# Kernel of a hybrid block on 8 cores: squares of the first tiles summed on TensorE block by block, the first h in two pieces, modulations turned by transposes

### Which function is being tuned?

```python
def rms_norm(x, g):
    xf = x.astype(jnp.float32)
    y = xf * lax.rsqrt(jnp.mean(xf * xf, axis=-1, keepdims=True) + EPS)
    return (y * g.astype(jnp.float32)).astype(x.dtype)

def ada_params(cond, w_ada, b_ada):
    mod = jax.nn.silu(cond) @ w_ada + b_ada
    shift, scale, gate = jnp.split(mod, 3, axis=-1)
    return shift[..., None, :], scale[..., None, :], gate[..., None, :]
...
        shift, scale, gate = ada_params(c, w_ada[layer], b_ada[layer])
        cshift, cscale, cgate = ada_params(c_ctx, w_ada[layer], b_ada[layer])
        h = rms_norm(x, norm_g[layer]) * (1.0 + scale) + shift
        hc = rms_norm(ctx, norm_g[layer]) * (1.0 + cscale) + cshift
        z = h @ w_in[layer]
        a_u, a_v, a_g, b_q, b_k, b_v, b_g = jnp.split(z, SPLIT_POINTS, axis=-1)
...
        out_a = chunk_sgu(a_u, a_v, a_g, sgu_norm_g[layer], w_spatial[layer], b_spatial[layer])
        out_b = neighborhood_attention(q, k, v, ck, cv, rpb[layer]).reshape(B, L, D_B) * jax.nn.silu(b_g)
        mix = jnp.concatenate([out_a, out_b], axis=-1) @ w_out[layer]
        new_x = x + gate * mix
```

### What does the change do?

- TensorE multiplies the squares of each block with ones as they come and sums them in PSUM: seven rounds of four tiles, the last for blocks 6 and 7, which VectorE adds. The adds of the other blocks go. VectorE squares the odd blocks, ScalarE the even ones. The warm-up products are cut from 36 calls to 18 + 3 + 6 + 1, set between the rounds, with 4 more behind them.
- Block 0 of h is made in two pieces of 256 tokens.
- Modulations are turned by transposes of 128x128, and VectorE sums the four quadrants. The matrix `pick` goes, and its factor 0.5 moves into the condition.
- Modulations 2 and 3 are summed apart, and the sums and turnings stand at other places among the products. Weight block 1 is loaded behind the modulation weights of block 1.
- GpSimd splits weight blocks 0 and 2. Left out of the diff are declarations of semaphores and the changes of index that follow from one fewer step in a count.

```diff
@@ -70,7 +70,7 @@
 B_MOD, QUADS = 4, 4
 B_SUMS, B_FIRST = (0, 1, 2, 3), 3
 B_RSTD = 4
-WARM_UP, WARM_ON = 36, 8
+WARM_UP, WARM_ON = {0: 18, 2: 3, 4: 6, 6: 1}, 7
 B_TURN = (1, 2, 3)
 FIRST_K, FIRST_V = (7, 5, 0, 1), (6, 2, 3)
 COL_BANKS, TOK_BANKS = (0, 1, 2, 3), (4, 5, 6, 7)
@@ -80,13 +80,14 @@
 
 
 HALF = KT // 2
-GROUPED = ((0,), (1,), (2, 3), (4, 5), (6, 7))
-SUM_AT = {0: 1, 1: 1, 3: 0, 5: 0}
+GROUPED = ((0,), (1,), (2,), (3,), (4, 5), (6, 7))
+SUMMING = {0: (2, 3), 1: (1, 3), 2: (0, 2), 3: (2, 4), 5: (0, 2)}
+PIECE = FIRST * P // 2
 STEPS = [[(k, c) for c in range(4)] for k in range(HALF)] + [[(k, c) for k in range(HALF, KT)] for c in range(4)]
 QUERY_TURNS = {0: (0, 1), 1: (2,), 3: (3,)}
 WEIGHTS_AT, BRANCHES_AT = (7, 10, 12, 15), (18, 20, 23, 26)
 POOL_WEIGHTS, POOL_BRANCHES, POOL_OUTPUTS = (11, 14, 16, 19), (22, 24, 27, 30), (18, 26)
-POOL_SPLITS = (*range(NKV + 2 * KT, NKV + 3 * KT), *range(NIN + HALF, NIN + KT))
+POOL_SPLITS = (0, 2, *range(NKV + 2 * KT, NKV + 3 * KT), *range(NIN + HALF, NIN + KT))
 
 
 def k_bank(t):
@@ -153,7 +154,7 @@
     cols = sb("cols_sb", [P, NCOL])
     gate_col = sb("gate_col", [P, KT])
     scale1 = sb("scale1", [P, KT])
-    cond_tanh, pick = sb("cond_tanh", [P, 2 * KT]), sb("pick", [P, 2])
+    cond_tanh, mod_sums = sb("cond_tanh", [P, 2 * KT]), sb("mod_sums", [P, 2, 2, 2])
     gq = sb("gq_scaled", [P, 1])
     a_col, b_col = (sb(n, [P, 2, KT]) for n in ("a_col", "b_col"))
     minus_half, ones = sb("minus_half", [P, 16]), sb("ones", [P, 2])
...
@@ -291,16 +295,16 @@
     def group_of(j):
         return next(i for i, group in enumerate(GROUPED) if j in group)
 
-    def mod_places(j):
-
-        at = 4 * GROUPED[group_of(j)].index(j)
-        return banks[:, B_MOD, at:at + 2], banks[:, B_MOD, at + 2:at + 4]
+    def mod_slots(i):
+
+        places = sorted(j % 3 for j in GROUPED[i])
+        return slice(places[0], places[-1] + 1, max(places[-1] - places[0], 1))
 
     late_loads = {BRING + 2 + k: NIN + HALF + k for k in range(HALF)} | {2 * H + 4 + k: NIN + KT + k for k in range(RAW)}
 
     def h_seq(t, half):
 
-        return KT + 2 * (t - FIRST) + half
+        return KT - 1 + 2 * (t - FIRST) + half
 
     def tokens_of(t):
         return GW if t == HALF_TILE else P
@@ -388,10 +392,9 @@
             for i in range(2, KT // 2):
                 load_first(i)
             load_mod(0)
-            for n in range(2):
-                load_w(n)
+            load_w(0)
             load_mod(1)
-            for n in range(2, 4):
+            for n in range(1, 4):
                 load_w(n)
             load_mod(2)
             for j in range(3, KT):
...
@@ -534,9 +537,17 @@
                     pool.wait_ge(qk_normed, i - 1)
                 nc.gpsimd.tensor_tensor(h_rstd[:, i % 2], h_meansq[:, i % 2], minus_half[:, 0:H], ALU.pow).then_inc(rooted, 1)
 
+            def split_w(n):
+                pool.wait_ge(w_hi, n + 1)
+                w = w_slot(n)
+                nc.gpsimd.tensor_tensor(w[:, 1, :], raw[n % RAW][:], w[:, 0, :].bitcast(F32), ALU.subtract
+                                        ).then_inc(w_split_pool, 1)
+
             pool.wait_ge(first_meaned, 1)
             nc.gpsimd.tensor_tensor(x_rstd[:, 0:FIRST], x_meansq[:, 0:FIRST], minus_half[:, 0:FIRST], ALU.pow
                                     ).then_inc(first_rooted, 1)
+            split_w(0)
+            split_w(2)
             for t in range(FIRST, FIRST + 2):
                 root_x(t)
             pool.wait_ge(ident_ready, 1)
@@ -548,15 +559,9 @@
                     root_x(t + 2)
                 root_heads(t)
 
-            def split_w(n):
-                pool.wait_ge(w_hi, n + 1)
-                w = w_slot(n)
-                nc.gpsimd.tensor_tensor(w[:, 1, :], raw[n % RAW][:], w[:, 0, :].bitcast(F32), ALU.subtract
-                                        ).then_inc(w_split_pool, 1)
-
             for t in range(OT):
                 root_heads(TILES + t)
-            for n in POOL_SPLITS[:KT]:
+            for n in POOL_SPLITS[2:KT + 2]:
                 split_w(n)
             for t in range(OT):
                 pool.wait_ge(va_meaned, t + 1)
@@ -647,12 +652,17 @@
                 for _ in range(count):
                     nc.tensor.matmul(banks[:, FIRST_K[0], 0:P], ident[:], ident[:], start=True, stop=True)
 
-            warm(WARM_UP)
-            pe.wait_ge(first_added, KT - 1)
-            for t in range(FIRST):
-                last = nc.tensor.matmul(banks[:, B_SUMS[t], 0:2], squares_T[:, 0, t * P:(t + 1) * P], ones[:],
-                                        start=True, stop=True)
+            for j in range(KT - 1):
+                warm(WARM_UP.get(j, 0))
+                if j < KT - 2:
+                    pe.wait_ge((even_squared, odd_squared)[j % 2], j // 2 + 1)
+                else:
+                    pe.wait_ge(last_added, 1)
+                for t in range(FIRST):
+                    last = nc.tensor.matmul(banks[:, B_SUMS[t], 0:2], squares_T[:, j, t * P:(t + 1) * P], ones[:],
+                                            start=(j == 0), stop=(j == KT - 2))
             last.then_inc(first_summed, 1)
+            warm(4)
 
             def sum_mods(i):
 
@@ -663,25 +673,18 @@
                     pe.wait_ge(cols_made, group[0])
                 for j in group:
                     pe.wait_ge(wmod_in[j % 3], 16 * (j // 3 + 1))
-                places = sorted(j % 3 for j in group)
-                slots = slice(places[0], places[-1] + 1, max(places[-1] - places[0], 1))
                 for k in range(KT):
                     rows = slice(k % QUADS * (P // QUADS), (k % QUADS + 1) * (P // QUADS))
                     last = nc.tensor.matmul(banks[rows, B_MOD, 0:2 * P * len(group)], cond_st[:, k, :],
-                                            w_mod[:, slots, k, :], start=(k < QUADS), stop=(k >= KT - QUADS))
+                                            w_mod[:, mod_slots(i), k, :], start=(k < QUADS), stop=(k >= KT - QUADS))
                 last.then_inc(mods_summed, 1)
 
             def turn_mods(i):
 
-                if i == 0:
-                    pe.wait_ge(pick_made, 1)
                 pe.wait_ge(mods_taken, i + 1)
-                places = sorted(j % 3 for j in GROUPED[i])
-                for j in GROUPED[i]:
-                    for s in range(2):
-                        at = (2 * places.index(j % 3) + s) * P
-                        last = nc.tensor.matmul(mod_places(j)[s], mod_part[i % 2][:, at:at + P], pick[:],
-                                                start=True, stop=True)
+                for s in range(2 * len(GROUPED[i])):
+                    at = slice(s * P, (s + 1) * P)
+                    last = nc.tensor.transpose(banks[:, B_MOD, at], mod_part[i % 2][:, at], ident[:])
                 last.then_inc(mods_turned, 1)
 
             sum_mods(0)
@@ -693,15 +696,19 @@
             turn_mods(0)
             warm(WARM_ON)
             for j in range(KT):
-                pe.wait_ge(h_split, j + 1)
+                if j:
+                    pe.wait_ge(h_split, j)
+                sum_at, turn_at = SUMMING.get(j, (None, None))
                 for weights, first_banks, done in ((w_a, FIRST_K, k_done), (w_b, FIRST_V, v_done)):
-                    pe.wait_ge(w_split, 2 * j + 1 + int(weights is w_b))
+                    pe.wait_ge(*split_count(2 * j + int(weights is w_b)))
                     for t, bank in enumerate(first_banks):
-                        if weights is w_a and j in SUM_AT:
-                            if t == SUM_AT[j]:
-                                sum_mods(group_of(j + 1))
-                            if t == SUM_AT[j] + 2:
-                                turn_mods(group_of(j + 1))
+                        place = t + FIRST * int(weights is w_b)
+                        if j == 0 and place in (0, 2):
+                            pe.wait_ge(piece_split, place // 2 + 1)
+                        if place == sum_at:
+                            sum_mods(group_of(j + 1))
+                        if place == turn_at:
+                            turn_mods(group_of(j + 1))
                         last = tile_product(t, bank, weights, j)
                         if j == KT - 1:
                             last.then_inc(done, 1)
@@ -989,14 +996,22 @@
 
             def square_first(j):
                 act.wait_ge(x_first_in[j // 2], 16)
-                nc.scalar.activation(squares_T[:, j], x_T[:, j], ACT.Square).then_inc(first_squared, 1)
+                nc.scalar.activation(squares_T[:, j], x_T[:, j], ACT.Square).then_inc(even_squared, 1)
 
             def take_first():
+                act.wait_ge(first_spread, 1)
                 nc.scalar.activation(rstd_bc[:], banks[:, B_FIRST], ACT.Copy).then_inc(first_taken, 1)
 
+            def round_piece(i):
+                at = slice(i * PIECE, (i + 1) * PIECE)
+                act.wait_ge(piece_scaled, i + 1)
+                act.wait_ge(cols_made, 1)
```

(149 more changed lines are left out.)

### Where does the old version spend its time?

One profiled execution on the slowest core, in us unless ns is written; L12 is line 12 of the kernel. 1 busy time (PEld: TensorE's weight loads), 2 busy tenths in 40 slices (PEclk: granted clock), 3 DMA queues, 4 the chain that ended last, 5 costly groups with the idle time before them and its releaser, 6 DMA issues.

```text
span 374.4 us, 6430 instructions; the slowest of 8 cores (369.4 to 374.4 us)
## 1 busy us (share of the span) xinstructions
PE 357.7 (96%) x2420; PEld 294.6 (79%) x2420; DVE 205.4 (55%) x454; ACT 169.5 (45%) x359; POOL 99.2 (26%) x95
## 2 busy tenths in 40 slices
PE   7889999999999999999999999999969979999996
PEld 7757668888888888888888888877858768778885
DVE  2565446885646623879325766543758766423422
ACT  3344325573445433526436713454668876512200
POOL 2100001341220220072350630008348969100000
PEclk9999999999999999999999999999999998999999
DMA  7998982369777277855539136314566972603022
GB/s 215 300 340 311 289 249 90 97 151 198 160 139 151 73 196 192 260 169 168 168 119 305 58 121 201 113 50 118 143 193 198 262 212 74 225 3 112 30 105 92
DMA packets 40543, 62.26 MB, mean 166 GB/s; under 512 B 17584, under 2 KB 22192, under 8 KB 39488
## 3 DMA queue, kind: packets, MB, share of 16 engines
q1 hardware_dynamic: 40512, 61.85, 56.6%
HBM read 57.29 MB, written 6.85 MB: 171 GB/s over the span
## 4 chain that ended last, share of the span: by engine, by line
PE 72%; issue 11%; POOL 8%; DMA 6%; SPq 1%; DVE 1%; ACT 0%; POOLq 0%; ACTq 0%
PE banks L317 20%; PE banks L318 20%; PE banks L319 20%; POOL bias L571 7%; DMA mod_blocks<-w_mod 6%; PE banks L880 2%; PE banks L715 2%; PE banks L670 2%; PE banks L630 2%; PE banks L857 1%; POOL w_a L554 1%; PE banks L820 1%; PE banks L683 1%; PE banks L843 1%; SPq L358 0%
## 5 line engine op out<-in xcount | busy, mean ns | idle before, releaser
L317 PE MATMUL banks<-act_hi,w_a 128*128 128x512 f32 x160 | 63.5, 397 | 0.0
L318 PE MATMUL banks<-act_lo,w_a 128*128 128x512 f32 x160 | 62.4, 390 | 0.0
L319 PE MATMUL banks<-act_hi,w_a 128*128 128x512 f32 x160 | 62.3, 390 | 0.0
L1237 DVE TENSOR_TENSOR w_a<-w_raw,w_a 128x512 fp32r<-128x512 f32 x52 | 35.1, 704 | 38.2 <-ACT w_a L969 37.9
L969 ACT ACTIVATE w_a<-w_raw 128x512 fp32r<-128x512 f32 x64 | 38.5, 628 | 36.9 <-DMA w_raw<-weights 23.9
L317 PE MATMUL banks<-w_a,act_hi 128*128 128x512 f32 x96 | 38.4, 400 | 1.3 <-DVE act_lo L1340 1.3
L571 POOL TENSOR_TENSOR bias<-mask,bias 128x440 f32<-128x440 f32 x32 | 35.9, 1135 | 13.1 <-DMA bias<-bias_tables 13.0
L318 PE MATMUL banks<-w_a,act_hi 128*128 128x512 f32 x96 | 37.4, 390 | 0.0
L319 PE MATMUL banks<-w_a,act_lo 128*128 128x512 f32 x96 | 37.4, 390 | 0.0
L535 POOL TENSOR_TENSOR h_rstd<-h_meansq,minus_half 128x8 f32<-128x8 f32 x14 | 23.9, 1711 | 50.0 <-DVE h_meansq L1279 49.9
L1522 DVE CUSTOM_DVE_ANT_0 scores<-banks,bias 128x696 f32<-128x696 f32 x32 | 28.0, 879 | 15.0 <-PE banks L843 9.3
(11 more groups left out here) (136 smaller groups left out, 664.1 us busy)
## 6 DMA issues: line engine op xcount, KB each, us to landing
w_raw<-weights SPq DMA_DIRECT2D x72, 256.0 KB, 4.0
mod_blocks<-w_mod SPq DMA_DIRECT2D x8, 1024.0 KB, 11.2
bias<-bias_tables SPq DMA_DIRECT2D x32, 220.0 KB, 4.4
w_gate<-w_gate SPq DMA_DIRECT2D x8, 512.0 KB, 5.7
x_t<-x_rows SPq DMA_DIRECT2D x6, 512.0 KB, 6.2
x_cols<-x_columns SPq DMA_DIRECT2D x6, 512.0 KB, 8.3
v_win<-v_rows SPq DMA_DIRECT2D x12, 240.0 KB, 4.8
v_rows<-v_sb SPq DMA_DIRECT2D x30, 80.0 KB
```

The source lines that it names most:

```text
L317: nc.tensor.matmul(bank, left[0], right[0], start=first, stop=False)
L318: nc.tensor.matmul(bank, left[0], right[1], start=False, stop=False)
L319: return nc.tensor.matmul(bank, left[1], right[0], start=False, stop=last)
L1237: nc.vector.tensor_tensor(w[:, 1, :], raw[n % RAW][:], w[:, 0, :].bitcast(F32), ALU.subtract).then_inc(w_split, 1)
```

### How long did it take before?

| what | value |
|---|---|
| time, median of 3 runs | 376.22 us (375.75 to 377.9) |
| the profiled execution's own time | 376.22 us |
| its span on the slowest core, core 7 | 374.4 us |
| spans of all cores | 369.4 to 374.4 us |
| TensorE matmuls, busy | 357.7 us, 96% of the span |
| TensorE weight loads, busy | 294.6 us |
| VectorE, ScalarE, GpSimd busy | 205.4, 169.5, 99.2 us |
| mean granted TensorE clock, core 7 | 0.995 |
| chain that ended last: TensorE, GpSimd, DMA | 72%, 8%, 6% of the span |

### What happened to the run time?

New time over old: 1.0098, so slower.

The changed kernel takes 380.24 us (median), the kernel before 376.24 us in the same comparison: ratio 1.0098, 95% interval 1.0069 to 1.0127. So the kernel is slower by 3.5 to 4 us, and past the upper end of the forecast range, 378.0 us.

The account below looks back on a forecast made before the run. TensorE was taken as the limit almost throughout where the change acts: 1.9 (start) - 0.4 (wait) - 1.7 (turning) + 0.2 (split sum) = 0.0 us, taken as -0.4 us for closer rounds, giving 375.8 us, between 373.2 and 378.0.

Parts of the forecast that it names:

- a first product 1.9 us later: Start of the kernel: first input product at some 22.3 us instead of 20.43 us, +1.9 us.
- That the rounds are bound by weight loads and outlast the squares: Start, TensorE: seven rounds at about 0.12 us per weight load end at about 17.2 us; last square ready near 12.8 us.
- The rival that rounds overlap and take half as long: Start: first product at about 19.2 us, time 373.2 us; faster by over 0.5% was given 0.28.
- What follows the sums: Start: four warm-up calls, first sum of modulations, spreading, scalings, columns and split take about 5.2 us, where it was 5.9 us.
- Between the products, forecast to win 1.9 us: TensorE between input products: less waiting and shorter turning, against a dearer split sum.
- Its three terms: Between the products: wait for weights of modulations 2 and 3 -0.4 us, turning -1.7 us, split sum +0.2 us.
- The rival named for slower: Turning: each transpose takes twice a pass of today, gives nothing back; start costs 2.3 us; 378.3 us; slower given 0.10.

### Why was the prediction wrong?

The forecast was no change: 375.8 us, from a first product 1.9 us later and equally much won back between the products. The time was 380.24 us against 376.24 us.

The main cause of the slower kernel is the new summing of the squares. TensorE sums the squares in seven rounds, and each round loads eight weights of 128 columns for two moving columns: 0.93 us at full clock (16 loads in 1.87 us), about twice that at half clock (16 in 3.53 us). With these and the warm-up calls between them TensorE is occupied until 16.72 us on core 7, where the last square was ready at 12.60 us, and four more calls follow. With nothing but the summing of before put back, the changed kernel took 376.85 us, and its first product came at 20.6 us (median over the cores) instead of 23.8 us. With nothing but the new summing, the kernel before took 380.01 us, with its first product at 24.9 us instead of 21.6 us. In both pairs the end of the first phase (the products of the eight blocks) moved by 3.2 us as well, so nothing behind the start absorbed the shift. From the kernel before to the changed one the first product moved by 2.3 us only (21.6 to 23.8 us), as the rest of the change starts it earlier, but the phase behind it took 0.8 us longer: its end moved by 3.2 us (70.9 to 74.1 us) and the median span by 2.9 us.

The steps one by one:

- That the rounds are bound by weight loads and outlast the squares: right. The forecast had the sums end at 17.2 us; they ended at 16.72 us on core 7. The rival that rounds overlap and take half as long did not come.
- What follows the sums, forecast at 5.2 us, took 6.9 us (16.72 to 23.60 us). This is the first step that failed: the first product came 3.2 us later than before on core 7, and 2.3 us in the median of the cores, where the forecast had 1.9 us. It priced four warm-up calls at 0.9 us and the first sum of modulations at 1.07 us, but both now run at half the granted clock, 0.50 in the window from 18 to 20 us: 2.04 us and 1.77 us. The price was taken from core 7 before, whose clock didn't fall there; on cores 1, 3, 5 and 6 of the same trace it had fallen for 6.8 us each, and their first products came at 21.9 to 22.7 us instead of 20.2 to 21.2 us. One core's timeline stood for eight. A window of core 3 before:

```profile
18.00:20.00 2.00, 2.00 (x12) 0.50 0.94 294
```

- That some core would be much later still was not in the sum. On core 0 after, the clock stayed at half for 13.7 us, and its start and its span are 3.7 us later than those of core 7. The kernel's time is that of the slowest core.
- Between the products, forecast to win 1.9 us, 0.7 us were lost on core 7: from the first product to the end of the phase 50.27 us, after 49.53 us. This is the second step that failed, by 2.6 us, and the larger one. Its three terms came out as priced: the wait for modulation weights (0.4 us) went; the turnings took 1.17 us instead of 2.79 us, and the sums 6.71 us instead of 6.56 us (from the start of each group of passes to the next product). What it put at nothing is new waits between the products. The sum for modulations 4 and 5 moved two product places back, and ScalarE's copy of it stands ahead of the rounding of weight block 7. ScalarE waited 5.13 us for that sum, and TensorE's weight load then waited 0.79 us for the block, and its products 0.71 us for h of the next one. With this sum alone put two places earlier, as it was before the change, the time was 378.77 us (ratio to the kernel before 1.0075 instead of 1.0098), and the two blocks took 12.64 us instead of 13.96 us. Even so the phase took 48.9 us, only 0.6 us less than before, where the forecast had 1.9 us less. A further wait of 0.43 us for h of block 1 stands in both. The rest, some 0.9 us, is spread over the product passes, and no run isolates it.
- The rest of the change at the start, such as h in two pieces: after one round of sums the first product comes at 20.6 us, 1.0 us before the median of the old kernel, and all of that is lost again by the end of the phase (70.9 us in both). Its parts were not separated, and the 1.0 us are in part the clock's: in that execution five cores had 3.4 us at half clock in the start, where four had 6.8 us before. So what else the change does comes out at 376.85 us, ratio 1.0016 (0.9983 to 1.0049).

The rival named for slower, transposes that cost as much as the old turnings, was wrong: 14 passes took 1.17 us where 28 had taken 2.79 us. The kernel became slower in another way.

How the loss divides within the start is known in part. Without the 14 filler calls (the warm-up calls between and behind the rounds) the kernel took 378.35 us (ratio 1.0070 instead of 1.0098), and six of eight cores started at 21.2 us instead of 23.8 us. What then remains of the difference lies in the rounds themselves and in cores that had 10 us or more at half clock; these two were not separated. In each of the ten runs without the calls the slowest core was one with a mean granted clock of 0.986 or less. No run shows why the stretch at half clock lasts 3.4 us on one core and 13.7 us on another that runs the same program, and core 3 after, which set the end of its execution, lost further time to a wait of 1.9 us for its half tile and a clock fall at 126 us, of which no experiment was made.

### What carries over to other kernels?

A matmul with two moving columns is not cheap: count its weight loads (eight for four tiles here, 0.93 us). Moving adds from an engine with slack to the engine that the whole kernel waits for pays only if that engine is idle at that time, and filler work queued ahead of a wait is a cost once the wait gets short: 14 such calls held the first product back by 2.6 us on most cores. Where a kernel's time is that of the slowest of eight cores, read the start on all of them, with the granted clock, before a step is priced from one. When a product of one engine is moved to a later place, look at what the engine that fetches it does in order behind that fetch.

### What did the runs show of the hardware?

- TensorE can be busy without a gap and still fall to half clock: on core 0 after it was busy 2.00 of 2.00 us in every window from 10 us on, and the granted clock fell from 1.00 to 0.50 at 11.8 us, during weight loads of 128 columns with 2 to 128 moving columns each, and stayed there for 13.7 us. The Trainium skill, page "TensorE: Matmul & The Clock Gate", section "What's actually happening", names two states, 1.2 and 2.4 GHz, of which the busy one is the fast one. The two levels agree with these rows; being busy by the profile's measure did not keep the fast one here.
- A weight load follows the granted clock: 16 in 1.87 us at full, 16 in 3.53 us at half clock, 0.117 and 0.221 us each. The Trainium skill, page "TensorE: Matmul & The Clock Gate", section "LDWEIGHTS (loading the stationary operand)", gives columns divided by 1.2, in ns, so 107 ns for 128 columns. That is near the first pace alone; for the second the measurement decides.
- The clock falls late in a run as well: before, core 7 had 3.4 us at half clock from 310 us on, behind a stretch in which TensorE was busy for 1.23 of 2 us:

```profile
308.00:310.00 2.00, 1.23 (x12) 1.00 0.40 117
310.00:312.00 2.00, 1.93 (x18) 0.50 0.31 101
```

- That fall is at most a part of why core 7 was the slowest before, with 374.4 us against 369.4 us of core 0, though its first phase ended earlier (70.0 us). From 240 us on TensorE waited for other engines 7.9 us on core 7 and 4.0 us on core 0, most of the difference for VectorE (core 7, then core 0). Which of the waits and the fall led to the other is not shown.

```profile
PE banks L843 <- DVE least L1522: 3.5, 3, 2.1
PE banks L857 <- DVE p_T L1531: 2.9, 3, 1.4
```

```profile
PE banks L857 <- DVE p_T L1531: 1.5, 2, 0.7
PE banks L843 <- DVE least L1522: 0.4, 1, 0.4
```
